# The order of the middle in a fused encoder block: dearer block pairs in the planner, and attention steps spread over the stages

## The diff under test

A pair costs 4096 in the plan in place of 2048, and an attention step 800 in place of 300. The 17 attention steps no longer come two after each pair of groups 1 to 3: each pair from the second one of group 1 on is followed by one step, and each of the last six by two. Nothing is computed otherwise; instructions keep their shapes and counts, and all line numbers below own_steps rise by 2.

```diff
+RUN_COST, ATT_COST = 8 * GW, 800
...
+    pairs = KT // 2
+    behind_att = [m for m in range((last - first) * pairs) if m]
+    twice = len(att) - len(behind_att)
     for n in range(last + 1):
-        for k in range(0, KT, 2):
-            side += [(4 * GW, ("grp", n, k)), (0, ("grp", n, k + 1))]
-            if k + 2 == FOLD_LAG and n:
+        for m in range(pairs):
+            side += [(RUN_COST, ("grp", n, 2 * m)), (0, ("grp", n, 2 * m + 1))]
+            if 2 * m + 2 == FOLD_LAG and n:
                 side.append((GW, ("fold", n - 1)))
+            done = (n - first) * pairs + m
             if n < first:
                 side += [(0, queries.pop(0)) for _ in range(2) if queries]
-            elif n < last:
-                side += [(300, att.pop(0)) for _ in range(2) if att and k + 2 > FOLD_LAG]
-        if n == last - 1:
-            side += [(300, step) for step in att]
-            att = []
+            elif done in behind_att:
+                side += [(ATT_COST, att.pop(0)) for _ in range(1 + (done in behind_att[-twice:]))]
```

## The computation

```python
h = layernorm([pads, meta, x])
proj = h @ w_in + b_in          # split into aq, ak, av, gq, gk, gv, gz, gb, ga, mga, mgb
ya = sliding_window_sink_attention(aq, ak, av, sinks)        # window 128, 16 heads, 4 kv heads
yb = gated_deltanet(gq, gk, gv, gz, gb, ga, ...)             # 8 heads of 128, a scan over chunks
merged = sigmoid(mga) * (ya @ w_branch_a) + sigmoid(mgb) * (yb @ w_branch_b)
h = layernorm(ALPHA * h + merged @ w_out + b_out)
h = layernorm(ALPHA * h + swiglu(h))                          # hidden width 2816
return h[:, CHUNK:]
```

## The kernel as it stood

| what | us |
|---|---|
| median of 3 runs | 545.01 (543.25 to 545.36) |
| the profiled execution, own time | 539.89 |
| its span, by core | 533.7 to 537.5 |
| TensorE busy | 452.7 (84%) |
| VectorE busy | 314.5 (59%) |
| ScalarE, GpSimd busy | 125.3 (23%), 126.3 (24%) |

### Profiler output for the unedited kernel

How to read it: one execution, slowest core, us unless ns; L and a number is a source line. 1 busy time by engine, 2 the same in 40 slices (tenths; PEclk the granted TensorE clock), 3 DMA queues, 4 the chain that set the end, 5 groups by cost and what they waited for, 6 DMA issues and landing times.

```text
span 537.0 us, 7670 instructions; the slowest of 8 cores (533.7 to 537.5 us)
## 1 busy us (share of the span) xinstructions
PE 452.7 (84%) x3049; PEld 345.0 (64%) x3049; DVE 314.5 (59%) x510; ACT 125.3 (23%) x229; POOL 126.3 (24%) x79
## 2 busy tenths in 40 slices
PE   0268979997997869987999798996997988899993
PEld 0268979987997659977996576753775632533431
DVE  3894865887777685678668756575564631200002
ACT  0415474453234420140013001231202100021100
POOL 0645631453234560142006500040000000000000
PEclk9999978998999698989999799797999978999997
DMA  7961511321124020142107999357322799999991
GB/s 205 272 230 32 146 40 47 111 71 49 40 80 137 20 79 1 40 120 78 40 1 212 296 338 329 100 215 225 127 96 101 201 331 292 332 330 333 337 316 33
DMA packets 24594, 85.73 MB, mean 160 GB/s; under 512 B 2848, under 2 KB 3232, under 8 KB 24560
## 3 DMA queue, kind: packets, MB, share of 16 engines
q1 hardware_dynamic: 24560, 85.25, 50.0%
HBM read 84.72 MB, written 0.26 MB: 158 GB/s over the span
## 4 chain that ended last, share of the span: by engine, by line
PE 56%; DVE 20%; issue 15%; ACT 4%; DMA 2%; POOL 1%; SPq 0%; POOLq 0%; DVEq 0%; ACTq 0%
PE ps L973 22%; PE ps L772 15%; PE ps L829 9%; DVE cacc L1385 4%; PE ps L799 3%; DMA xin<-in_xseq 2%; DVE XT L1442 2%; PE ps L950 2%; DVE h_mixed L1312 1%; DVE cacc L1383 1%; DVE XT L1443 1%; PE ps L895 1%; DVE state L1506 1%; DVE X L1444 1%; PE ps L911 1%
## 5 line engine op out<-in xcount | busy, mean ns | idle before, releaser
L772 PE MATMUL ps<-hT,whi 128*128 128x264 f32 x544 | 108.7, 300 | 2.8 <-DVE hT L1362 2.8
L1727 POOL TENSOR_TENSOR low_wst<-wst,whi 128x1024 fp32r<-128x1024 f32 x29 | 72.0, 2494 | 106.8 <-ACT whi L1084 106.8
L772 PEld LDWEIGHTS ps<-hT,whi 128*128 128x128 f32 x544 | 89.0, 199 | 4.1 <-issue 2.1
L772 PE MATMUL ps<-hT,low_wst 128*128 128x264 f32 x272 | 80.1, 294 | 0.0
L1385 DVE SCALAR_TENSOR_TENSOR cacc<-cbuf,col,cacc 128x528 f32<-128x528 f32 x48 | 67.2, 1399 | 1.7
L973 PE MATMUL ps<-X,U 128*128 128x128 f32 (+3 forms) x432 | 52.5, 268 | 14.1 <-DVE X L1444 13.2
L973 PEld LDWEIGHTS ps<-X,U 128*128 128x128 f32 (+3 forms) x432 | 46.3, 179 | 23.0 <-issue 21.7
L772 PEld LDWEIGHTS ps<-hT,low_wst 128*128 128x128 f32 x272 | 54.2, 199 | 0.0
L973 PE MATMUL ps<-Y,XT 128*128 128x128 f32 (+1 forms) x352 | 46.7, 287 | 0.7 <-issue 0.5
L973 PEld LDWEIGHTS ps<-Y,XT 128*128 128x128 f32 (+1 forms) x352 | 43.3, 200 | 2.5 <-issue 1.6
L799 PE MATMUL ps<-hT,whi 128*128 128x256 f32 (+1 forms) x96 | 34.4, 372 | 0.9 <-ACT cbuf L1114 0.9
(11 more groups left out here) (263 smaller groups left out, 715.6 us busy)
## 6 DMA issues: line engine op xcount, KB each, us to landing
wst<-in_wstream SPq DMA_DIRECT2D x66, 512.0 KB, 8.9
more_kv<-in_wstream SPq DMA_DIRECT2D x25, 512.0 KB, 10.4
more_h<-in_wstream SPq DMA_DIRECT2D x24, 512.0 KB, 10.2
more_whi<-in_wstream SPq DMA_DIRECT2D x18, 512.0 KB, 17.1
more_work<-in_wstream SPq DMA_DIRECT2D x8, 512.0 KB, 15.3
more_att<-in_wstream SPq DMA_DIRECT2D x6, 512.0 KB, 13.9
more_ktok<-in_wstream SPq DMA_DIRECT2D x4, 512.0 KB, 12.9
xin<-in_xseq SPq DMA_DIRECT2D x3, 512.0 KB, 13.2
```

The source lines that it names most:

```text
L772: mm = nc.tensor.matmul(dst, w, v[:, k, at:at + n], start=start and m == 0, stop=stop and m == 2)
L1727: nc.gpsimd.tensor_tensor(low_block(b), raw_block(b), whi[:, b % RING, :].bitcast(F32), ALU.subtract).then_inc(w_lo, 1)
```

## Forecast, written ahead of the run

TensorE and VectorE take turns, neither full. Terms for A to H summed to -18.1 us; with 3.1 given back for low clock, -15.0, so 530.0 us from a median of 545.01, range 521 to 543.

## On the chip

The kernel now needs 3.0% less time.

The changed kernel takes 527.47 us (median of 6 runs, 526.01 to 529.94) against 544.93 (6 runs, 541.0 to 545.59): the ratio is 0.970, 95% interval 0.966 to 0.974. The forecast was 530.0, range 521 to 543. The profiled execution took 527.43, 12.5 less than the one of before. In some executions, whatever the kernel, the cores of one die are granted a lower clock and take some per cent longer; ratios are given only where both kernels have enough executions without this on one chip.

What follows compares the result with a forecast made beforehand.

Steps and rivals of the forecast that it cites:

- A: First stretch, with chunk 1's Gram stages and levels, 51.27 us: 18 more columns and one more POOL weight split, +5.8 us.
- F: Stretch with chunk 4's Gram stages and `w`: longest wait and low clock go, VectorE work ahead of `w` comes, -4.8 us.
- B: Stretch ahead of chunk 2's levels: split of block 28 leaves `s`, most of the wait before `p` goes, -3.9 us.
- 3.1 given back for new low clock: Allowance for low clock after remaining or new waits before `y1`, `y1` and `f`: 3.1 us, bounds 0 and 7.
- C: Chunk 2's levels: 18 columns go, four pairs come, empty levels leave PE idle; 31.3 us, +5.1.
- D: Stretch with chunk 3's Gram stages: POOL's query convolution leaves, scores 0 and a fold come in, -2.8 us.
- E: 34.90 us stretch: 3.9 of work, waits for `prob` and before `z6`, and 2.4 of low clock go; -8.6 us.
- G: Stretch with chunk 4's level 4: a pair, a fold, a `prob` wait and low clock go, unit 3's scores come; -3.4 us.
- H: Last stretch before the rest: a pair, a `prob` wait of 2.8 and 1.7 of low clock go; -5.5 us.
- The rest: The 101.75 us after the eight lettered stretches: same instructions, change 0, with bounds 0 and 1.7.
- The waits move: Rival: PE or VectorE waits for ScalarE in new places, half the late stretches' gain lost, 6.9 us; 537 us, chance 0.18.
- The slower case: Rival: VectorE's chain holds the last two chunks, so removing PE's waits frees nothing; 551 us, chance 0.07.

Runs made afterwards that it cites:

- single blocks: The changed kernel with the two blocks of a pair placed apart, 2048 each; 532.57 and 529.86 us, no ratio.
- price 3072: The changed kernel with a pair at 3072 in place of 4096; 528.06 us, ratio 0.956 to the kernel before.
- twelve early columns: Changed kernel with fold and scores behind `w` and three pairs in PE's waits, plus twelve columns between chunk 1's two `y1`; 527.88 us, ratio 0.959.

## Review

### Why the prediction was right, and where it was not

- **The total.** -15.0 forecast, -12.5 between the two profiled executions, -13.2 as the mean of the cores' sums. It was right in sign and size, but in part by luck: A came 3.1 lower than forecast, F 5.5 and B 1.7 higher, and the 3.1 given back for new low clock met most of the difference.
- **A, +5.8 forecast, +2.7 measured.** Of the three terms, nine columns in the levels (2.7) cost 2.0; the other two, five columns on PE's path (2.1) and POOL's split under the Gram stage (1.0), cost 0.4 together: from `p` of chunk 0 to the first `y1`, 21.3 became 21.7. Before, PE was idle for 2.08 us ahead of that `y1`; in the changed kernel it isn't, so the five columns filled a wait that I had not counted.
- **B, -3.9, measured -2.2.** The wait ahead of `p` fell from 1.86 to 0.19 and the clock is 1.00, as said. VectorE is busy for 19.61, below the floor of 20.0, but stands idle for 3.6 us of the 23.22, where the 21.5 allowed 1.5: that allowance was too small.
- **C, +5.1, measured +4.8.** Right in sum, not in its terms: empty levels last 3.86 in place of 4.26, and a level with a pair 6.23 where the sum's prices give 4 x 0.81 + 1.86 + 0.2 = 5.3. The argument that a pair uses room badly because it fills only one gap fell with the single blocks.
- **D and E, -2.8 and -8.6, measured -2.5 and -8.9.** The `XT` operations of chunk 3 are at 691 ns on average. Moving the queries back costs 6.4 us in D, more than the 2.7 + 2.3 of the sum, since low clock follows.
- **F, -4.8 forecast, +0.7 measured.** This is the step that failed. It named the mechanism (PE's `y1` waits for `w`'s bank behind the fold, the scores, the exponents and the sums, 3.3 us) but had that wait too short and the clock wrong. The terms for waits were -4.01, +3.3 and +0.7, so idle as before; measured, PE's idle in F grew by 2.3 (5.78 to 8.09), with 5.07 in that one wait. The term for low clock was -1.8, as if it all went; measured, it takes up to 4.8 (0.13 of 36.81) in place of 1.8. PE is ahead of VectorE in this stretch, so the wait taken from `prob` came back where PE next needs VectorE, with low clock behind it. The return for new low clock, 3.1 us over B, F and H, was all needed in F (2.65 by `y1` and the pair, 2.07 + 3.68 for 1.16 + 1.94); B and H have none. Even with all of it F would have been at -1.7. The prediction had said that it is wrong if F stays over 34, and F is 36.8: by that sign its account of this stretch fell.
- **G and H, -3.4 and -5.5, measured -4.1 and -4.6.** Within 1 us each as sums, and the clock is at 0.99 and 1.00 as the terms for low clock assumed.
- **The rest, 0, measured +0.9**, between the 0 and 1.7 named as its bounds.
- **Rivals.** "The waits move" is what happened in F, while G and H kept their gain, so it was partly true at once with the forecast. The slower case is out: E to H gave 16.9. The clock did not fall in C's empty levels: C has 1.00 on all eight cores with three of them, and the rule of the Trainium skill, "TensorE: Matmul & The Clock Gate", section "A second HAM failure mode: psum-queue depth-cycling", that short idles between groups may drop the clock by themselves, is again not borne out by such levels. The stream of weights did not fall behind: the rest is longer by 0.9 only.
- **What the prediction did not ask** is which half of the change earns the time. It summed both as if each had its share. By A to H either alone gives 85 to 95% of it.

Open: why price 3072 and single blocks shorten stretches beyond the waits named, the length of a stage in chunk 2's levels, and what decides whether the low level follows a wait of 2 to 3 us.

### What to carry to other kernels

When PE and VectorE take turns, follow a removed wait to the next place where the one engine needs the other, and price it there before booking the gain: 4.01 us for `prob` gave way to 5.07 us for `AT`, 3.0 of them for a fold and one unit's scores and sums that stand ahead of `w`. Two edits that relieve the same stretches can be substitutes, so run each alone before crediting either. And look for the steps that stand on the chain's engine ahead of a bank that PE needs: moving a fold and one unit's scores behind `w` gave 3 us, filling three of PE's waits with its own work another 4, without a change in any price.

### What the hardware showed that I had not expected

The same idle of 2.06 us ahead of the same matmuls was followed by the lower level on seven cores and not on the eighth, with 2.7 us between them. In the changed kernel on the second chip it was one core of eight: after 1.79 us ahead of the second `y1` of chunk 2, C is 32.95 at PEclk 0.95 on core 6 and 31.3 at 1.00 on the others. And the 2.54 us for `prob` had the lower level behind it on all eight cores of one kernel and on none of the next. In these runs low clock after a wait of 2 us is a chance, not a term.

In the rest the granted clock can be reduced while PE is busy without a break. The changed kernel on the second chip, core 0, ten microseconds each (length, busy time of the engines, PEclk, DMA share, GB/s):

```profile
461.00:471.00 10.00, 10.00 (x40) 3.23 (x38) 0.42 (x1) 2.79 (x4) 0.00 (x0) 0.81 1.00 333
481.00:491.00 10.00, 10.00 (x41) 3.35 (x40) 0.42 (x1) 0.98 (x2) 0.00 (x0) 0.81 1.00 317
```

and the kernel with twelve early columns, core 4:

```profile
461.00:471.00 10.00, 10.00 (x49) 3.28 (x46) 0.42 (x1) 1.58 (x3) 0.00 (x0) 1.00 1.00 327
481.00:491.00 10.00, 10.00 (x50) 3.31 (x48) 0.29 (x1) 0.66 (x2) 0.00 (x0) 1.00 1.01 308
```

and core 7 of the same execution, on the same die:

```profile
461.00:471.00 10.00, 10.00 (x42) 3.16 (x38) 0.42 (x1) 0.98 (x2) 0.00 (x0) 0.81 1.00 337
```

PE is busy for the whole of each window and DMA moves about as much, but PEclk is 0.81 in some and 1.00 in others. The rest is 113.4 us for the first core, 98.2 for the second and 113.0 for the third. This is as large as what the change gives; the changed kernel has a rest of 100 to 104 us on one chip and 109 to 116 on another, so it is not part of what the change does, and it is why kernels were compared by the stretches ahead of it. What sets it was not found.
